# Gated memory: where VectorE and ScalarE run the first two cache steps of a prompt tile

## The diff under test

VectorE runs the first cache step of a prompt tile together with the second one, after the maxima, where it had run it in front of them. The fifth tile keeps its order. ScalarE runs the second cache step directly behind the first, in front of the four exponentials of the weights, where it had run it behind them, in all five tiles. TensorE's program is unchanged.

```diff
@@ -911,13 +911,12 @@
                 else:
                     act.wait_ge(c_free, upto(c_free, 1))
                 f(vx[0:n, :, 0:HD], heads(Z(t, "c_v", n)), ACT.Copy).then_inc(c_vx, 1)
-                cache_steps(C_STEPS[0])
+                cache_steps(C_STEPS[0] + C_STEPS[1])
 
                 act.wait_ge(c_t, upto(c_t, t + 1))
                 for h in range(HEADS):
                     c = t * HEADS + h
                     f(wexp[0:n, h, 0:n], wexp[0:n, h, 0:n], ACT.Exp, bias=gi[0:n, c:c + 1]).then_inc(c_w, 1)
-                cache_steps(C_STEPS[1])
 
                 act.wait_ge(c_mt, upto(c_mt, t + 1))
                 f(we[0:n], wx[0:n], ACT.Exp).then_inc(c_exps, 1)
@@ -1305,8 +1304,8 @@
 
                 link(V.scalar_tensor_tensor(gp[0:n], mp[0:n], T("start" + sfx_, n), g_t, ALU.add, ALU.max))
                 tt(diag[0:n, :, 0:n], rep(T("ident", n)[:, 0:n], HEADS), b3(gp[0:n], n), ALU.mult).then_inc(c_dg, 1)
-                cache_steps(C_STEPS[0])
                 if samp:
+                    cache_steps(C_STEPS[0])
                     sample_queries("c_q")
                 dve.wait_ge(c_row, upto(c_row, t + 1))
                 mr = mrow_flat[0:n, 0:HEADS * n]
@@ -1319,7 +1318,7 @@
                 V.tensor_copy(mtb[0:n, HEADS:], b_t)
                 link(tt(mtb[0:n, 0:HEADS], b_t, mcol[0:n], ALU.add))
                 link(V.tensor_scalar(wx[0:n, HEADS:], mtb[0:n, 0:HEADS], -1.0, None, ALU.mult), c_mt)
-                cache_steps(C_STEPS[1])
+                cache_steps(C_STEPS[1] if samp else C_STEPS[0] + C_STEPS[1])
 
                 dve.wait_ge(c_last, upto(c_last, t + 1))
                 link(V.tensor_copy(lastv[0:n], ps[0:n, 5, 0:2 * HEADS]))
```

## The program it belongs to

```python
b = jnp.cumsum(lfc, -1)
a = b + m[..., None]
dmat = jnp.where(causal, b[..., :, None] - b[..., None, :] + ic[..., None, :], -jnp.inf)
m_t = jnp.maximum(a, jnp.max(dmat, -1))          # the maxima
w_in = jnp.exp(dmat - m_t[..., None])            # the weights' exponentials
w_st = jnp.exp(a - m_t)
s = jnp.einsum('bhld,bhmd->bhlm', qc, kc) * w_in
num = jnp.einsum('bhlm,bhmd->bhld', s, vc) + w_st[..., None] * jnp.einsum('bhld,bhde->bhle', qc, c)
...
c = g_st[..., None, None] * c + jnp.einsum('bhld,bhle->bhde', kc * g_in[..., None], vc)
```

## The kernel as it stood

| what | value |
|---|---|
| time, median of 3 runs | 1789.06 us (1775.97 to 1796.46) |
| the profiled execution: its time, its span | 1780.62 us, 1778.8 us |
| mean granted TensorE clock | 0.889 |
| busy: PE, DVE, ACT, POOL | 1507.0, 636.7, 317.8, 130.0 us |
| chain that ended last: PE, issue, DVE, DMA, ACT | 61%, 16%, 12%, 6%, 2% |
| prompt tiles 0 to 3 of the gated memory, first layer, begin at | 310.5, 326.5, 344.4 and 361.5 us; the fifth tile at 378.9 us |

### Its profile

The page is one execution under the profiler, slowest core; times in us unless marked ns, Lnnn a source line. Parts: engine busy times, 40 slices in busy tenths (PEclk is TensorE's granted clock), DMA queues, the critical chain, the costliest instruction groups (busy, mean ns, idle before and its releaser), DMA issues.

```text
span 1778.8 us, 19022 instructions
## 1 busy us (share of the span) xinstructions
PE 1507.0 (85%) x7296; PEld 848.7 (48%) x7296; DVE 636.7 (36%) x1392; ACT 317.8 (18%) x663; POOL 130.0 (7%) x118
## 2 busy tenths in 40 slices
PE   4999998878969749999499999887887982999990
PEld 2455556555644424544244655654654451545440
DVE  1132134754653511111332404476466442111116
ACT  1001012322410101111111000333132010111112
POOL 0000100100000050000200010101000005000002
PEclk9999998777969869999699999988687995999995
DMA  8038543455531459998802302554462324899974
GB/s 290 0 119 237 146 125 121 139 160 111 138 146 43 142 201 341 370 375 319 306 0 72 123 6 93 130 171 131 108 132 87 105 112 172 328 370 365 369 267 171
DMA packets 135949, 317.58 MB, mean 179 GB/s; under 512 B 51396, under 2 KB 81604, under 8 KB 114756
## 3 DMA queue, kind: packets, MB, share of 16 engines
q1 hardware_dynamic: 106688, 187.44, 31.3%
q0 software_dynamic: 12672, 86.51, 15.9%
q10 hardware_dynamic: 16516, 42.63, 6.2%
HBM read 267.35 MB, written 49.19 MB: 178 GB/s over the span
## 4 chain that ended last, share of the span: by engine, by line
PE 61%; issue 16%; DVE 12%; DMA 6%; ACT 2%; POOL 2%; SPq 0%; POOLq 0%; DVEq 0%; ACTq 0%
PE ps L1716 20%; PE ps L2043 7%; PE ps L2001 6%; PE ps L2060 3%; DVE ring L1069 3%; PE ps L1820 3%; PE ps L1719 2%; DMA kbuf<-in_cache_k,idx_k 2%; PE ps L1783 2%; DMA ring<-in_w_out 1%; PE ps L1765 1%; DVE z L1069 1%; PE ps L1802 1%; PE ps L1749 1%; PE ps L1943 1%
## 5 line engine op out<-in xcount | busy, mean ns | idle before, releaser
L1716 PE MATMUL ps<-ring,xT 128*128 128x512 f32 (+1 forms) x896 | 369.5, 572 | 7.0 <-DMA ring<-in_w_in 6.2
L2043 PE MATMUL ps<-ring,z 128*128 128x512 f32 x608 | 270.9, 599 | 1.9 <-ACT z L810 1.9
L1716 PEld LDWEIGHTS ps<-ring,xT 128*128 128x128 f32 x896 | 170.7, 192 | 193.3 <-issue 181.3
L2043 PEld LDWEIGHTS ps<-ring,z 128*128 128x128 f32 x608 | 114.2, 193 | 132.2 <-issue 131.5
L810 ACT ACTIVATE ring<-ps 128x512 f32<-128x512 f32 (+2 forms) x186 | 96.1, 539 | 382.4 <-PE ps L1820 199.0
L1069 DVE TENSOR_TENSOR z<-ps,vbuf 128x512 f32<-128x512 f32 (+3 forms) x84 | 47.6, 570 | 306.3 <-PE ps L1716 274.0
L810 ACT ACTIVATE z<-ps 128x512 f32<-128x512 f32 (+2 forms) x154 | 80.0, 543 | 425.9 <-PE ps L2043 249.2
L2060 PE MATMUL ps<-ring,z 128*128 128x512 f32 x304 | 136.9, 593 | 2.3 <-DVE z L1573 2.3
L1069 DVE TENSOR_TENSOR z<-z,ps 128x256 f32<-128x256 f32 x38 | 16.0, 421 | 295.7 <-ACT z L810 295.7
L2001 PE MATMUL ps<-ring,xT 128*128 128x512 f32 x256 | 112.9, 601 | 3.0 <-DMA ring<-in_w_out 3.0
L1820 PE MATMUL ps<-tab,kbuf 128*128 128x128 f32 x512 | 95.6, 318 | 12.0 <-DMA kbuf<-in_cache_k,idx_k 6.8
(11 more groups left out here) (251 smaller groups left out, 1589.9 us busy)
## 6 DMA issues: line engine op xcount, KB each, us to landing
ring<-in_w SPq DMA_DIRECT2D x114, 1024.0 KB, 8.6
ring<-in_w_in SPq DMA_DIRECT2D x12, 2048.0 KB, 10.4
z<-expert_rows ACTq DMA_DIRECT2D x38, 512.0 KB, 9.0
expert_rows<-z ACTq DMA_DIRECT2D x38, 512.0 KB, 8.4
expert_rows<-zero SPq DMA_DIRECT2D x1, 12288.0 KB, 53.5
ring<-in_w_out SPq DMA_DIRECT2D x4, 2048.0 KB, 10.8
vbuf<-in_b_in SPq DMA_DIRECT2D x2, 1670.0 KB, 15.0
ring<-in_w_in SPq DMA_DIRECT2D x2, 1072.0 KB, 6.4
```

Of the source, the lines that this page charges most:

```text
L1716: m = mm(ps[0:n, i % 4, 0:w], xTv[:, k, t * P:t * P + n], slab[at % 3][:, k, 0:w], start=(k == 0), stop=(k == KD - 1))
L2043: m = mm(ps[:, 2 + s, :].rearrange("p (w f) -> p w f", w=2), xgT[s][:, q, :], w13[s][:, :, q, :], start=(q == 0), stop=(q == KD - 1))
```

## A guess before measuring

The prediction took a chain from engine to engine as the bound of the prompt tiles; delays of 0.9, 1.9 and 0.8 us made 3.6 us a layer, 7 in two, giving 1796 us, between 1780 and 1808.

## Timing with the edit

The kernel now needs 0.64% more time.

The change makes the kernel a little slower: the ratio to the kernel before is 1.0064, 95% interval 1.0035 to 1.0094, which on 1783.9 us is 11 us (6 to 17).

A forecast was written before the change was run, and what follows sets the result against it.

The forecast's parts named there:

- Nothing starts earlier: Gated memory's prompt tiles: the moved VectorE steps ran while VectorE waited, so removing them starts no maximum earlier; no gain.
- Tile 0: 0.9 us: Tile 0: VectorE's step behind the maxima (0.5) delays TensorE's product (0.4) in front of the last-row product; 0.9 us.
- the strongest way to a clearly slower kernel: Gated memory: longer waits lower TensorE's clock, 18 us in all, ending at 1814 us; chance 0.08 for slower by over 1%.
- Tile 2: 1.9 us: Tile 2: ScalarE's g = 6 waits for VectorE's g = 5, so the last small exponential ends 1.9 us later.
- Tile 3: 0.8 us: Tile 3: the copy in front moves the four exponentials, so the next copy, awaited by TensorE, comes 0.8 us later.
- Tile 1: no cost: Tile 1: it has slack, as its last small exponential waits for VectorE until 335.6 us; nothing added.
- The key gathers move along: Key gathers, issued by the cache steps themselves: expected to move with them and hide little of the added delay.
- the 3.6 us a layer of the forecast: Prompt tiles of one layer: the delays added in tiles 0, 2 and 3 together, 3.6 us.

The follow-up runs named there:

- runs 1 to 4: Against the kernel before: VectorE's part alone 1.0016, ScalarE's part alone 0.9983, whole change with tile 0's product later 1.002, whole change with tile 0's wait filled 1.0022.

## Review

### Why the prediction was right or wrong

The forecast was a time slightly longer and within 1% of before: 7 us more, 1796 us in all. Measured were 11 us more (0.64%, interval 0.35 to 0.94) and 1796.99 us. **The main cause of the measured outcome is a wait that the change puts into tile 0 of the gated memory in each layer.** VectorE's first cache step there, moved behind the maxima, feeds a product of TensorE that stands in front of the last-row product of the main chain. TensorE waits 1.11 us for it and then falls to 1.2 GHz for ten microseconds, and the tile takes 20.5 us instead of 16.4. Tile 0 took 20.9 us with VectorE's part of the change alone, 16.4 with ScalarE's part alone, and 16.3 and 16.5 with the whole change once that single product was moved one step later. The second cause is tile 2, where ScalarE's exponentials now wait behind VectorE's moved step: 1.6 us a layer. Together the prompt tiles lose 10.7 us in the two layers. So the cause is shown for the time of these tiles; how much of it the total holds stays open, as said at the end of this section.

Point by point:

- *Nothing starts earlier.* Right. The moved steps had run while VectorE waited for TensorE's row product; the scan starts 3.23 us after the tile's start as before, with VectorE idle for 2.17 us in front of it instead of 1.72.
- *Tile 0: 0.9 us.* This term was mis-sized and is the step that failed. The chain of waits was read rightly: the last-row product comes 0.91 us later. But the tile lost 4.1 and 4.0 us, since TensorE's clock fell behind the wait: eight products that took 1.11 us take 1.97. With the wait filled by products that nobody uses, the granted clock of the tile was 0.85 and 0.87 instead of 0.62, and the tile took 17.7 and 17.5 us, though the links came later still. The lower clock had been named as the strongest way to a clearly slower kernel, spread over the whole stage (0.81 to 0.70, 18 us, 1814 us). It came in one tile of four and cost about 3 us in each layer, which is why the total stayed within 1%. The Trainium skill, page "TensorE: Matmul & The Clock Gate", section "HAM oscillation — how this bites in real kernels", describes a like pattern for waits of 3 to 5 us on a DMA: TensorE waits between two bursts, its clock is throttled, and the next burst starts slow. The traces here agree in part: they show the fall behind much shorter waits on another engine, 1.11 us, and 0.72 us with VectorE's part alone, and not at once but 1.1 and 2.0 us after the wait had ended.
- *Tile 2: 1.9 us, since ScalarE's g = 6 now waits for VectorE's g = 5 behind the maxima and the weights' exponentials queue behind it.* Right in mechanism, a little high: 1.6 us in both layers. It takes both halves of the change: VectorE's part alone cost 0.6 us there, ScalarE's alone 0.2.
- *Tile 3: 0.8 us, since the copy in front moves the exponentials.* Wrong: the tile took 0.3 us less than before, and 0.1 us more (17.50 us against 17.42 in the first layer) with ScalarE's part alone. The forecast took the copy's start from the trace of before, where TensorE's turning of the keys in front of it took 0.97 us; after the change, and with ScalarE's part alone, it took 0.66. And the forecast let the exponentials start at the copy's end, where ScalarE starts them about 0.1 us before it. What was left fitted into time that ScalarE had spent waiting for VectorE.
- *Tile 1: no cost.* Right, within 0.3 us.
- *The key gathers move along.* Not told apart. What follows the prompt tiles varies by more than the 3.6 us a layer of the forecast: the fifth tile and the prompt's attention behind it together took 131.5 and 135.9 us in the profile before and 137.5 and 135.2 after, with 61 and 68 us of them at the low clock, and 72 and 65.

So the time named was hit partly by luck, because errors cancelled: 3 us too little in each tile 0, 0.3 us too much in each tile 2 and 1.1 in each tile 3, and a median of before that turned out 5 us lower over 17 runs than over the first three. What stays open is how much of the 10.7 us reaches the end of the kernel. The change measured 1.0064 and 1.007 on two occasions, which fits all of it arriving (10.7 us is 0.6%). But with VectorE's part alone, which loses 9.6 us in the same tiles, the ratio was 1.0016 (0.9987 to 1.0046). And with both costs taken away (tile 0's product one step later, ScalarE's old order in tile 2) the ratio came back to 0.9986 (0.9936 to 1.0035), while the median of all executions, 1791.98 us, stayed that of the change on the same chip, 1791.83.

### What to carry to other kernels

When a filler is moved on one engine, look up who consumes its result and what stands behind that consumer in the other engine's program: here a 0.5 us step without any hurry held up the main chain, because TensorE's program had its product in front of the last-row product. A wait that a move puts on TensorE is priced at both clocks; look in the trace at what the granted clock did behind waits of this kind, since the clock cost about three times as much as the wait here. And a step that runs while its engine waits anyway, as VectorE's did here, gains nothing by being moved away.

### What the runs showed of the hardware

By the clock records of the traces, the low clock in tile 0 is no matter of luck: it took 15.0 to 16.5 us of the tile in all six tiles 0 with the unfilled wait (two layers each of the change twice and of VectorE's part alone), and 4.7 to 6.3 us in all ten without it, at the tile's start. Elsewhere it comes and goes: the same part of the kernel, the prompt's attention up to the merge, took 83.6 us in the first layer of the kernel before (23.9 us of it at the low clock) and 90.4 us after the change (37.5). Where it had been kept out of tile 0 it sometimes stood in tile 2: with tile 0's wait filled, tile 2 ran at 0.76 instead of 0.86 and took 19.4 and 19.7 us instead of 18.7, and with tile 0's product moved one step later it did so in one layer of two (0.85 and 0.76), but in neither once ScalarE had its old order there as well (0.91 and 0.86). That the one brings the other is not shown. The spread of the totals goes with the clock: of the 35 executions of the kernel before on the chip of runs 1 to 4, the fastest, 1773.16 us, had a mean granted clock of 0.895 and the slowest, 1813.33 us, one of 0.867. That is some 14 us for 0.01 of the clock, more than the whole effect measured here. The Trainium skill, page "TensorE: Matmul & The Clock Gate", section "What's actually happening", notes that the number of slow products at a kernel's start differs from run to run of the same kernel; no run here shows that start apart.
